# A hybrid RG-LRU and mLSTM block on Trainium2: the second half of the mLSTM convolution moved from TensorE to ScalarE and VectorE

## What was changed

From the third tile on both halves of the mLSTM convolution go by taps. Per period that leaves out `m_conv(Q, 1)` (four 128x512 matmuls); the fourth tap with the bias goes to ScalarE (`m_tap(Q, 1)`) and the other three to VectorE (`m_taps(Q, 1)`). VectorE's order becomes `m_taps(Q, 0)`, `step_b(P, 3)`, `m_taps(Q, 1)`, `heads_norm(P)`, gap 9, `r_conv(Q, 0)`, where it was `m_taps(Q, 0)`, `step_b(P, 3)`, `r_conv(Q, 0)`, `heads_norm(P)`, gap 9. The gates of the second recurrent half come later in the period, the transposing transfer of the keys is issued at the end of the period before, and the order in the first tile, in the last period and of some early loads is altered.

```diff
     def by_taps(Q, e2):
-        return e2 == 0 and TURN <= Q < NP
+        return TURN <= Q < NP
# TensorE
             step_b(P, 0)
-            if by_taps(P, 0):
-                rg_gates(P, 1)
             gap(P, 3)
             step_a(P, 1)
             outer(P, 1)
+            if by_taps(P, 0):
+                rg_gates(P, 1)
+            if P > 0 and h == 0:
+                heads_back(P - 1)
             out_gates(P, 1)
-            if P > 0:
+            if h in (1, 2) or P == 3:
                 heads_back(P - 1)
...
             outer(P, 2)
+            if h == 3 and t > 0:
+                heads_back(P - 1)
...
-            x_next(P, 8)
+            if t > 0:
+                x_next(P, 8)
...
+            if t == 0:
+                x_next(P, 8)
             project(("mz" if t > 0 else "rz", P, int(t == 0)))
             step_b(P, 3)
             gap(P, 9)
             if Q < NP:
                 if not by_taps(Q, 0):
                     m_conv(Q, 0)
-                m_conv(Q, 1)
+                if not by_taps(Q, 1):
+                    m_conv(Q, 1)
# ScalarE
-        def m_tap(Q):
-            c = 2 * (Q % 4)
-            after(E, ("mx", Q, 0))
-            E.wait_ge(sem("ym_up"), 2 * (Q - 2) + 1)
+        def m_tap(Q, e2):
+            c = 2 * (Q % 4) + e2
+            after(E, ("mx", Q, e2))
+            E.wait_ge(sem("ym_up"), 2 * (Q - 2) + e2 + 1)
...
             gap(P, 2)
+            if t == 0:
+                state_read(P, 1)
+            rg_decay(P, 0)
+            if not by_taps(P, 0):
+                rg_decay(P, 1)
+            if t > 0:
+                state_read(P, 1)
+            rg_square(P, 0)
+            if not by_taps(P, 0):
+                rg_square(P, 1)
...
+            gap(P, 3)
             if by_taps(P, 0):
                 rg_tanh(P, 1)
-            rg_decay(P, 0)
-            rg_decay(P, 1)
-            state_read(P, 1)
-            rg_square(P, 0)
-            rg_square(P, 1)
...
-            gap(P, 3)
+                rg_decay(P, 1)
+                rg_square(P, 1)
             out_gates(P, 1)
...
             if t > 0:
                 mz_silu(P, 0)
+            if by_taps(Q, 1):
+                m_tap(Q, 1)
# VectorE
-        def m_taps(Q):
-            c = 2 * (Q % 4)
-            E.wait_ge(sem("c_act"), 2 * (Q - TURN) + 1)
+        def m_taps(Q, e2):
+            c = 2 * (Q % 4) + e2
+            E.wait_ge(sem("c_act"), 4 * (Q - TURN) + 1 + e2)
...
             step_b(P, 0)
-            if by_taps(P, 0):
-                rg_input(P, 1)
-            if more and h == 3 and not by_taps(P, 0):
-                gate_shift(t + 1)
             gap(P, 3)
             step_a(P, 1)
             state(P, 1)
             if more and h == 3 and by_taps(P, 0):
                 gate_peaks(t + 1)
+            if more and h == 3:
                 gate_shift(t + 1)
-            if h == 0 and heads_by_dma(P - 1):
+            if by_taps(P, 0):
+                rg_input(P, 1)
+            if h == 0 and P > 0:
                 heads_out(P - 1)
...
             rg_out(P, 0)
-            rg_scan(P, 1)
+            if t > 0 and Q < NP:
+                rg_scan(P, 1)
             gap(P, 8)
...
             state(P, 3)
+            if t == 0:
+                rg_scan(P, 1)
...
             if by_taps(Q, 0):
-                m_taps(Q)
+                m_taps(Q, 0)
                 step_b(P, 3)
-                r_conv(Q, 0)
+                m_taps(Q, 1)
             else:
+                step_b(P, 3)
                 if Q < NP:
                     r_conv(Q, 0)
-                step_b(P, 3)
             heads_norm(P)
+            if Q == NP:
+                heads_out(P - 1)
             gap(P, 9)
+            if by_taps(Q, 0):
+                r_conv(Q, 0)
# GpSimd, before the first period
+        e.dma_start(out=wa[:], in_=wgate_d[0], max_dma_last_dim=4096).then_inc(sem("wa_in"), 16)
+        e.dma_start(out=wx[:], in_=wgate_d[1], max_dma_last_dim=4096).then_inc(sem("wx_in"), 16)
         e.dma_start(out=wv[:], in_=wqkv_d[2], max_dma_last_dim=4096).then_inc(sem("wv_in"), 16)
         diag(1)
-        e.dma_start(out=wa[:], in_=wgate_d[0], max_dma_last_dim=4096).then_inc(sem("wa_in"), 16)
-        e.dma_start(out=wx[:], in_=wgate_d[1], max_dma_last_dim=4096).then_inc(sem("wx_in"), 16)
# SyncE
+        rows_in(("x", 1, 0))
         feed_h(4)
         for P in range(NP):
...
-            if keys_by_dma(P):
-                keys_turn(P)
...
-            if P == 0:
-                rows_in(("x", 1, 0))
-            if P == 0:
+            if P == 1:
                 e.dma_start(out=gpost_bc[:], ...)
...
             feed_h()
+            if Q < NP and keys_by_dma(Q):
+                keys_turn(Q)
             gap(P, 10)
```

More of the change, by code:

```diff
@@ L806, in mz_silu @@
             E.do(e.activation(szm[:, e2, :], bank(b), AF.Silu)).then_inc(emptied[b], 1)
-        def m_tap(Q):
-            c = 2 * (Q % 4)
-            after(E, ("mx", Q, 0))
-            E.wait_ge(sem("ym_up"), 2 * (Q - 2) + 1)
-            E.do(e.activation(c32[:, Q % 2, 0, :], mxb[:, 0, 3:3 + T], AF.Identity, bias=pv[:, PV_MCB, c:c + 1], scale=pv[:, PV_MCW + 3, c:c + 1])).then_inc(sem("c_act"), 1)
+        def m_tap(Q, e2):
+            c = 2 * (Q % 4) + e2
+            after(E, ("mx", Q, e2))
+            E.wait_ge(sem("ym_up"), 2 * (Q - 2) + e2 + 1)
+            E.do(e.activation(c32[:, Q % 2, e2, :], mxb[:, e2, 3:3 + T], AF.Identity, bias=pv[:, PV_MCB, c:c + 1], scale=pv[:, PV_MCW + 3, c:c + 1])).then_inc(sem("c_act"), 1)
         def conv_silu(Q, e2):
@@ L816, in conv_silu @@
             if by_taps(Q, e2):
-                E.wait_ge(sem("c_taps"), 3 * (Q - TURN) + 3)
-                E.do(e.activation(c32[:, Q % 2, 0, :], c32[:, Q % 2, 0, :], AF.Silu)).then_inc(sem("c_act"), 1)
+                E.wait_ge(sem("c_taps"), 6 * (Q - TURN) + 3 * e2 + 3)
+                E.do(e.activation(c32[:, Q % 2, e2, :], c32[:, Q % 2, e2, :], AF.Silu)).then_inc(sem("c_act"), 1)
                 return
@@ L948, in _ @@
             gap(P, 2)
+            if t == 0:
[8 more added lines that the diff above has]
+                rg_square(P, 1)
+            if more and h == 3 and not by_taps(P, 0):
+                gate_exp(t + 1)
+            if more and h < 2 and t > 0:
+                x_square(t + 1, 2 * h)
+            gap(P, 3)
             if by_taps(P, 0):
                 rg_tanh(P, 1)
-            rg_decay(P, 0)
-            rg_decay(P, 1)
-            state_read(P, 1)
-            rg_square(P, 0)
-            rg_square(P, 1)
-            if more and h == 3 and not by_taps(P, 0):
-                gate_exp(t + 1)
-            if more and h < 2:
-                x_square(t + 1, 2 * h)
-            gap(P, 3)
+                rg_decay(P, 1)
+                rg_square(P, 1)
             out_gates(P, 1)
@@ L966, in _ @@
                 gate_exp(t + 1)
-            if more and h < 2:
+            if more and h < 2 and t == 0:
+                x_square(t + 1, 2 * h)
+            if more and h < 2 and t > 0:
                 x_scale(t + 1, 2 * h)
@@ L973, in _ @@
             rg_root(P, 1)
+            if more and h < 2 and t == 0:
+                x_scale(t + 1, 2 * h)
             if Q < NP:
@@ L986, in _ @@
                 if by_taps(Q, 0):
-                    m_tap(Q)
+                    m_tap(Q, 0)
                 rx_tap(Q, 1)
@@ L1109, in m_taps @@
                 if jj > 0:
-                    E.wait_ge(sem("c_taps"), 3 * (Q - TURN) + jj)
-                E.do(e.scalar_tensor_tensor(c32[:, Q % 2, 0, :], mxb[:, 0, jj:jj + T], pv[:, PV_MCW + jj, c:c + 1], c32[:, Q % 2, 0, :], ALU.mult, ALU.add)).then_inc(sem("c_taps"), 1)
+                    E.wait_ge(sem("c_taps"), 6 * (Q - TURN) + 3 * e2 + jj)
+                E.do(e.scalar_tensor_tensor(c32[:, Q % 2, e2, :], mxb[:, e2, jj:jj + T], pv[:, PV_MCW + jj, c:c + 1], c32[:, Q % 2, e2, :], ALU.mult, ALU.add)).then_inc(sem("c_taps"), 1)
         def rg_input(P, p2):
@@ L1353, in _ @@
             step_b(P, 1)
-            if P > 0 and not heads_by_dma(P - 1):
-                heads_out(P - 1)
             if more and h == 3:
                 gate_diagonal(t + 1)
+            if (h in (1, 2) or P == 3) and not heads_by_dma(P - 1):
+                heads_out(P - 1)
             gap(P, 5)
@@ L1374, in _ @@
             rg_scan(P, 0)
-            if h == 3 and heads_by_dma(P - 1):
+            if h == 3 and t > 0 and Q < NP:
                 heads_out(P - 1)
@@ L1504, in mx_halo @@
             h = Q % 4
-            if Q > 0:
+            if by_taps(Q - 1, 1):
+                E.wait_ge(sem("c_taps"), 6 * (Q - TURN))
+            elif Q > 0:
                 look(E, ("cv", Q - 1, 1))
-            if by_taps(Q - 1, 0):
-                E.wait_ge(sem("c_taps"), 3 * (Q - TURN))
             if opens(Q, 0):
@@ L1529, in c_cast @@
             if by_taps(Q, e2):
-                E.wait_ge(sem("c_act"), 2 * (Q - TURN) + 2)
+                E.wait_ge(sem("c_act"), 4 * (Q - TURN) + 3 + e2)
             else:
```

## The computation

```python
xn = rms_norm(x, g_pre)
proj = xn @ w_in            # r_x, r_z, m_x, m_z, m_o, m_i, m_f, gate_r, gate_m
# recurrent branch
u = causal_dwconv(r_x, rg_conv_w, rg_conv_b)          # 4 taps, per channel
h_r = rg_lru(u, headwise(u, rg_w_a) + rg_b_a, headwise(u, rg_w_x) + rg_b_x, rg_lambda)
y_r = h_r * silu(r_z)
# mLSTM branch
c = silu(causal_dwconv(m_x, ml_conv_w, ml_conv_b))    # 4 taps, per channel
q = headwise(c, ml_w_q); k = headwise(c, ml_w_k) / 16; v = headwise(m_x, ml_w_v)
h_m = mlstm_chunkwise(q, k, v, m_i + ml_b_i, log_sigmoid(m_f + ml_b_f))   # chunks of 128
h_m = head_norm(sigmoid(m_o) * h_m) * ml_norm_g + ml_skip * c
y_m = h_m * silu(m_z)
y = sigmoid(gate_r) * (y_r @ w_branch_r) + sigmoid(gate_m) * (y_m @ w_branch_m)
out = x + rms_norm(y @ w_out, g_post)
```

## Where the time went without the edit

| | before |
|---|---|
| device time, median of 3 | 1464.88 us (1462.35 to 1693.43) |
| profiled execution: its own time | 1465.03 us |
| profiled execution: span of the slowest core | 1463.5 us |
| TensorE busy | 1377.1 us (94%) |
| VectorE busy | 1101.9 us (75%) |
| ScalarE busy | 1005.4 us (69%) |
| GpSimd busy | 346.8 us (24%) |
| busy in the steady stretch 740 to 910 us, of 170 us | TensorE 165.10, VectorE 139.34, ScalarE 123.27 |
| busy in a fourth period, 1003 to 1046 us, of 43 us | TensorE 41.91, VectorE 40.18, ScalarE 30.23 |
| granted TensorE clock | 0.91 of full speed up to 120 us, 0.97 from 120 to 240 us, 0.99 to 1.00 up to 1400 us |

### Profiler output for the unedited kernel

The page is one execution under the profiler, slowest core; times in us unless marked ns, Lnnn a source line. Parts: engine busy times, 40 slices in busy tenths (PEclk is TensorE's granted clock), DMA queues, the critical chain, the costliest instruction groups (busy, mean ns, idle before and its releaser), DMA issues.

```text
span 1463.5 us, 23553 instructions; the slowest of 8 cores (1456.0 to 1463.5 us)
## 1 busy us (share of the span) xinstructions
PE 1377.1 (94%) x7422; PEld 720.1 (49%) x7560; DVE 1101.9 (75%) x1988; ACT 1005.4 (69%) x1688; POOL 346.8 (24%) x701
## 2 busy tenths in 40 slices
PE   5788899999899999999999999999999999999898
PEld 3444445554455544455455544555445554555443
DVE  4477766678777987779878797778978798678734
ACT  6688767676677767777777667777677776666622
POOL 5443413323121222202321112211321122111101
PEclk9899999999999999999999999999999999999999
DMA  9997899886676578664765657755676646546374
GB/s 185 189 214 161 167 229 201 194 205 167 206 186 171 141 210 196 156 190 127 237 180 152 194 156 199 184 167 153 193 198 168 187 119 209 137 145 188 97 247 132
DMA packets 190395, 261.12 MB, mean 178 GB/s; under 512 B 84032, under 2 KB 84544, under 8 KB 190272
## 3 DMA queue, kind: packets, MB, share of 16 engines
q1 hardware_dynamic: 177504, 236.44, 56.2%
q0 software_dynamic: 12768, 23.15, 11.6%
HBM read 227.36 MB, written 37.75 MB: 181 GB/s over the span
## 4 chain that ended last, share of the span: by engine, by line
PE 63%; DVE 16%; ACT 8%; issue 5%; DMA 5%; POOL 3%; SPq 0%; DVEq 0%; POOLq 0%; ACTq 0%; another core or an unknown queue 0%
PE ps L368 21%; PE ps L554 12%; PE ps L540 11%; PE ps L564 4%; PE ps L493 4%; DVE s_u L1102 4%; DVE s_c L1111 2%; DMA s_ringH<-wbig 2%; DMA s_xt<-x 1%; DVE s_ti L1128 1%; PE ps L518 1%; PE ps L533 1%; PE ps L452 1%; PE ps L428 1%; ACT s_tr L788 1%
## 5 line engine op out<-in xcount | busy, mean ns | idle before, releaser
L368 PE MATMUL ps<-s_xnT,s_ringH 128*128 128x512 bf16 x1999 | 472.3, 382 | 7.1 <-DVE s_to_ L1183 3.9
L368 PEld LDWEIGHTS ps<-s_xnT,s_ringH 128*128 128x128 bf16 x2048 | 199.5, 98 | 230.2 <-issue 6.7
L540 PE MATMUL ps<-s_xnT,s_ringG 128*128 128x512 bf16 x997 | 237.6, 380 | 1.2
L1535 POOL CAST s_cbf<-s_c 128x512 bf16<-128x512 f32 x64 | 53.0, 844 | 488.3 <-ACT s_c L818 417.4
L1102 DVE SCALAR_TENSOR_TENSOR s_u<-s_rxf,s_pv,s_u 128x512 f32<-128x512 f32 x192 | 162.8, 849 | 4.6
L540 PEld LDWEIGHTS ps<-s_xnT,s_ringG 128*128 128x128 bf16 x1024 | 100.1, 98 | 112.5 <-issue 0.8
L889 ACT ACTIVATE s_trm<-ps 128x512 f32<-128x512 f32 x128 | 76.4, 597 | 95.8 <-PE ps L540 89.9
L554 PE MATMUL ps<-s_ymT,s_ringG 128*128 128x512 bf16 x497 | 120.6, 379 | 6.7 <-DVE s_ymT L1235 6.0
L1176 DVE SCALAR_TENSOR_TENSOR s_Cst<-s_Cst,s_gcol,ps 128x514 f32<-128x514 f32 x112 | 83.4, 744 | 55.2 <-ACT s_Cbf L877 50.0
L493 PE MATMUL ps<-s_ringH,s_xnT 128*128 128x256 bf16 x1024 | 122.9, 273 | 0.5 <-ACT s_tr L779 0.3
L564 PE MATMUL ps<-s_ringG,s_yT 128*128 128x512 bf16 x512 | 120.2, 381 | 2.4 <-DVE s_trm L1270 1.4
(11 more groups left out here) (152 smaller groups left out, 2484.6 us busy)
## 6 DMA issues: line engine op xcount, KB each, us to landing
s_ringH<-wbf SPq DMA_DIRECT2D x280, 256.0 KB, 3.1
s_ringG<-wbf SPq DMA_DIRECT2D x280, 256.0 KB, 3.2
s_xt<-x SPq DMA_DIRECT2D x64, 512.0 KB, 5.3
out<-s_xt SPq DMA_DIRECT2D x31, 512.0 KB, 3.9
s_ringH<-wbig POOLq DMA_DIRECT2D x40, 256.0 KB, 8.8
wbf<-s_ringH SPq DMA_DIRECT2D x40, 256.0 KB, 7.7
s_ringG<-wbig POOLq DMA_DIRECT2D x40, 256.0 KB, 7.9
wbf<-s_ringG SPq DMA_DIRECT2D x40, 256.0 KB, 6.4
```

Of the source, the lines that this page charges most:

```text
L368: i = E.do(e.matmul(bank(b), ringH[:, s, k, :], xnT[:, tb, k, :], start=k == 0, stop=k == KC - 1))
L540: i = E.do(e.matmul(bank(b), ringG[:, s, k, :], xnT[:, it[1] % 3, k, :], start=k == 0, stop=k == KC - 1))
L1535: E.do(e.tensor_copy(cbf[:, e2, :], c32[:, Q % 2, e2, :])).then_inc(sem("cbf_up"), 1)
```

## Forecast, written ahead of the run

TensorE was taken as the bound: 1465 - 21 (convolution) - 9 (gates) - 7 (early gains) = 1428 us, plus 21 given back in new waits = 1449 us; 8 in 10 between 1433 and 1464.

## On the chip

The edit cost 4.5% of the run time.

| | before | after |
|---|---|---|
| device time, median | 1463.62 us (1461.15 to 1693.43) | 1529.05 us (1526.13 to 1657.19) |
| ratio after to before, 95% interval | | 1.0446 (1.0418 to 1.0475) |
| span of the slowest core, its mean granted TensorE clock | 1463.5 us, 0.987 | 1527.3 us, 0.972 |
| TensorE busy | 1377.1 us (94%) | 1390.2 us (91%) |
| VectorE busy | 1101.9 us (75%) | 1145.5 us (75%) |

A forecast was written before the change was run, and what follows sets the result against it.

The forecast's parts named there:

- what bounds the kernel: Steady stretch, where the change acts: TensorE is the bound, busy 165.1 us of 170, against VectorE's 139.3.
- what the move saves: m_conv(Q, 1) leaves TensorE in 24 periods, near 0.9 us each: 21 us off the bounding engine.
- the early gains: First tile's earlier state read shortens waits for Cbf; last period and earlier weight loads give more: 7 us together.
- the later gates: Second recurrent gates move behind the cast they wait for: 9 of 10.6 us of TensorE waiting taken back.
- the size of what is given back: New waits from VectorE's three more taps per period: 4 to 6 us per tile, taken as 3.5, six times, 21 us.
- the bank of the output scaling ahead of `queries`: End of a fourth period: output scaling empties the bank about 2.3 us later, so queries wait near 3 us.
- the cast after `r_conv`: Other periods: the recurrent cast, 4 us early before, comes later and is due sooner: 0.5 to 1.5 us waiting each.
- The strongest way to the other side: VectorE paces the fourth period, 6.5 us per tile lost, early gains fail: 1472 us; slower by over 2% had 0.03.

## Review

### Why the prediction of 1449 us was wrong

**The main cause.** At each period's end VectorE has to empty the PSUM banks of the merge items and of the output scaling before TensorE wants them. At the end of a first period in the kernel before, VectorE had done so 1.6 us ahead of time. The change puts two delays there: three more taps, 2.5 us, and a wait of 2.1 us for `rs`, the inverse root of the head norm for 128 x 4 values (`heads_root`). GpSimd makes `rs` only behind the cast of `r_conv`'s result, and that cast is now a late one. TensorE, with four matmuls less, also comes sooner. It then stands for a bank 3.0 us at the end of a first period, 2.1 us after a second, and 2.0 and 1.5 us at the end of a fourth; the 2.0 us come from the taps alone (12.2 us in six waits, with `rs` late or not). At the start of the fourth it stands 3.3 us for data, the masked scores `smT`, which VectorE makes late because it waited for `rs`. With `rs` made ahead of that cast and nothing else altered the kernel took 1469.2 us instead of 1529.1; with the second half of the convolution back on TensorE and nothing else altered, 1465.1 us. With both it took 1453.2 us, ratio 0.9907. In the changed order, `r_conv` behind the head norm, neither delay costs more than 21 us alone; together they cost 79 us against that last kernel. The old order doesn't spare the taps either. Added alone to the kernel before, with `r_conv` ahead of the head norm as it was, they made it 1517.7 us, with VectorE's waits for `rs` at 20.4 us as before: there it is `r_conv` and the taps that hold the banks of `queries`, 2.3 to 2.4 us at three of the four period ends.

**Right: what bounds the kernel, and what the move saves.** The prediction took TensorE for the bound and 0.9 us per period off it. 96 matmuls are gone from it, and the group of the convolutions takes 15.7 us where it took 39.2 us, overlaps included.

**Right: the early gains, but under-sized.** It counted 7 us for the first tile and the last period. At the end of the fifth period the kernel is 13 us ahead of the old one, at 213.3 instead of 226.4 us, the end behind the last head norm is 2.5 us shorter, and TensorE's wait of 6.9 us for the state copy `Cbf` is gone.

**Half right: the later gates.** It took 9 us back from the wait for the second recurrent cast, 1.5 us per tile. That wait, 10.6 us in all, is gone. But the time isn't shorter for it: with the second half back on TensorE and `rs` ahead of the cast a steady tile took 171.9 us, against 172.1 us in the kernel before. In that kernel TensorE waited 12.5 us for the mLSTM state `Cst` (3.3 us before) and 9.0 us for a bank of the output scaling at the output items (1.4 us before).

**Wrong: the step that failed, the size of what is given back.** It named two right places, the bank of the output scaling ahead of `queries` and the cast after `r_conv`, and sized them at 3.5 us per tile. With `rs` ahead of the cast they measured as foreseen or less: 2.0 us for the output scaling (it took near 3 us) and 0.9 us for the cast at the end of a first period (it took 0.5 to 1.5 us). Its own terms for the cast, 2.3 + 1.5 + 1.3 us later and 0.9 us sooner wanted against 4 us early, make up to 2.0 us and not 1.5, and its sum of 4 to 6 us per tile was cut to 3.5 for an overlap that it took from no row. The failed step lies behind the cast. It followed `r_conv` to the cast, and didn't follow the cast to what stands behind it in GpSimd's order, `heads_root`, for which VectorE waits ahead of the merge item. VectorE's waits for `rs` rose from 20.4 to 47.3 us over the span. The wait of 3.3 us for `smT` in the fourth period was not in the sum at all. A steady tile would have taken 172.1 - 3.5 - 1.5 = 167.1 us without new waits, by the prediction's own terms, and takes 184.8 us: 17.7 us given back, five times the 3.5. Of these, 1.3 us are the gain of the gates that didn't come. Some 7.0 us more are the taps with `rs` ahead of the cast (a tile of 175.4 us, against 171.9 with the second half on TensorE, where it should have been 3.5 us less). The other 9.4 us come with `rs` behind the cast.

**Wrong by omission: the clock.** The sum priced TensorE's waits at their own length. After the wait of 3.00 us the granted clock was 0.53 in the stretch measured, the level of 1.2 GHz, and eight matmuls took 3.36 us instead of 1.89. An estimate over the span, from its mean granted clock, is a loss of (1 - 0.972) x 1527.3 = 43 us, against (1 - 0.987) x 1463.5 = 19 us before and (1 - 0.990) x 1467.2 = 15 us with `rs` ahead of the cast: 24 us more than before. The busy times can't confirm it to better than about 10 us. TensorE's idle time rose by 51 us and its busy time by 13 us, though the convolutions take 23.5 us less, and of the kernel before 138 of 7560 matmul records are missing. By the Trainium skill, "TensorE: Matmul & The Clock Gate", section "HAM oscillation — how this bites in real kernels", TensorE can fall back to the slow clock after a wait again and again, and each time loses half of the slow stretch. The trace agrees in part: the slow matmuls behind the 3.00 us cost 1.5 us (3.36 less 1.89), near half, and at the end of a fourth period eight took 3.10 us. But such a wait isn't followed by the slow clock each time.

**The strongest way to the other side** was VectorE as the pacing engine in the fourth period, at 1472 us; slower by over 2% had a chance of 0.03. Its direction was right, and its mechanism was not: in three steady tiles VectorE is busy 441 of 553 us, less densely than before (421 of 518). It isn't short of time, it is late at given points. The Trainium skill, "PSUM — Partial Sum Buffer", section "Engine vs sequencer instructions", says that the queues of ScalarE, VectorE and GpSimd are strictly first in, first out. The trace agrees twice: at 950 us `rs` has its inputs and waits behind a cast until 953.99, and the merge item waits behind VectorE's operation on `rs` until 955.23.

**What stays open.** With `rs` ahead of the cast the taps still cost 0.0145, 21 us. TensorE then waits 12.7 us for the recurrent cast, 12.2 us for the output scaling and 6.8 us for the cast of the mLSTM convolution (1.2 us in the kernel before), a third path of the taps, by way of ScalarE and GpSimd, that the prediction didn't have. How the 21 us divide among these wasn't measured, and an order of VectorE that hides them wasn't tried, nor was `rs` ahead of the cast in the old order. The split of the rest of the change into gates, first tile and keys' turn wasn't measured either.

### What to carry to other kernels

When an instruction is moved later, follow it through every in-order engine: to its consumer, to whatever stands behind that consumer in its queue, and back to whoever waits for that. Look above all for an instruction that empties a buffer of the bounding engine, and compare its end with the time at which the buffer is wanted. Here the slack was 1.6 us at the place shown, two delays of 2.5 and 2.1 us stood against it, and moving a 1 us operation on the least busy of these engines ahead of a cast gave 60 us back. Costs of delays that meet at one slack don't add up: 21 and 17 us alone were 79 us together. And a bounding engine's wait can cost more than its length: here 3.0 us, and then 1.5 us in clock.

### What the runs showed of the hardware

The slow clock doesn't follow every wait of like length. In the kernel after, the wait of 3.27 us for `smT` comes six times, at the start of six fourth periods. After the one shown here the matmuls ran at full speed (TensorE's timeline):

```profile
1050.77 0.39 PE L533 MATMUL ps<-s_Cbf,s_qT 128*128 128x257 bf16 x2
1051.07 1.89 PE L564 MATMUL ps<-s_ringG,s_yT 128*128 128x512 bf16 x8
```

The granted clock of the 3 us that begin half a microsecond after each of the six was 0.51, 1.00, 1.00, 1.00, 0.64 and 0.50. Taken the same way, after the six waits at the end of the first periods (2.99 to 3.52 us) it was 0.63, 1.00, 0.52, 0.54, 0.50 and 0.50, and after those at the end of the second periods (2.10 to 2.12 us) 0.50, 1.00, 1.00, 1.00, 1.00 and 0.50. So the slow clock followed a wait of 2.1 us twice, and three times it didn't follow one of 3.3 us.

The clock's part can be estimated from a trace, as 24 us here. The length of a wait alone didn't tell in these runs whether the slow clock follows it.
